# The halo columns of an FFN block: copied from PSUM by VectorE instead of ScalarE

## The diff under test

`halo` is written by VectorE, in front of the first tap of the block, with a semaphore of its own (`halo_done`); ScalarE's `t0_done` counts one step a block instead of two. The wait for `hfix_done` in `taps` moves from the first block pair's end to its beginning, since VectorE now overwrites `halo`.

```diff
+        halo_done = sem("halo_done")
...
             def up(f):                                   # ScalarE
                 act.wait_ge(bank_full[s.bank], s.full)
-                act.activation(out=halo[:, which, g, :], in_=bank(s.bank)[:, 510:512],
-                               func=AF.Copy).then_inc(t0_done, 1)
                 act.activation(out=gv[n % NG][:, which, :], in_=bank(s.bank), func=AF.Identity,
                                scale=pv(q, PV_FW + 3 * ch + 2), bias=pv(q, PV_FB + ch)).then_inc(t0_done, 1)
...
             def hfix_row(f):                             # VectorE
-                    dve.wait_ge(t0_done, 2 * 44 * q)
+                    dve.wait_ge(halo_done, 44 * q)
...
             def taps(f):                                 # VectorE
-                dve.wait_ge(t0_done, 2 * (44 * q + 2 * g + which) + 2)
+                e = 44 * q + 2 * g + which
+                if g == 0 and which == 0:
+                    dve.wait_ge(hfix_done, q + 1)
+                dve.wait_ge(t0_done, e + 1)
+                dve.tensor_copy(out=halo[:, which, g, :], in_=bank(s.bank)[:, 510:512]).then_inc(halo_done, 1)
                 dve.scalar_tensor_tensor(out=dst[:, which, 1:512], in0=bank(s.bank)[:, 0:511],
...
                 dve.wait_ge(tap_done, 5 * n + 2 * which + 2)
+                dve.wait_ge(halo_done, e + 1)
                 if which:
-                    if g == 0:
-                        dve.wait_ge(hfix_done, q + 1)
                     dve.tensor_tensor(out=dst[:, :, 0:2], in0=dst[:, :, 0:2], in1=hfix[:, :, g, :],
```

## The program it belongs to

```python
h = rmsnorm(x, g_ffn[l])
up = causal_dwconv(h @ w_up[l], ffn_conv_w[l], ffn_conv_b[l])   # 3 taps
gate, val = jnp.split(up, 2, axis=-1)
x = x + (jax.nn.silu(gate) * val) @ w_down[l]
```

## The kernel as it stood

| what | value |
|---|---|
| time, median of 3 runs | 2837.74 us (2833.68 to 2844.22) |
| the profiled execution's own time | 2846.9 us |
| span of its slowest core | 2845.3 us (all cores: 2818.9 to 2845.3) |
| TensorE matmuls, busy | 2138.1 us (75%) |
| VectorE, busy | 1622.6 us (57%) |
| ScalarE, busy | 1692.1 us (59%) |
| GpSimd, busy | 581.1 us (20%) |

### Profiler output for the unedited kernel

One profiled execution on the slowest core, in us unless ns is written; L12 is line 12 of the kernel. 1 busy time (PEld: TensorE's weight loads), 2 busy tenths in 40 slices (PEclk: granted clock), 3 DMA queues, 4 the chain that ended last, 5 costly groups with the idle time before them and its releaser, 6 DMA issues.

```text
span 2845.3 us, 36492 instructions; the slowest of 8 cores (2818.9 to 2845.3 us)
## 1 busy us (share of the span) xinstructions
PE 2138.1 (75%) x9312; PEld 855.1 (30%) x9312; DVE 1622.6 (57%) x2301; ACT 1692.1 (59%) x2535; POOL 581.1 (20%) x552
## 2 busy tenths in 40 slices
PE   6568757587778878677777877798777887877786
PEld 2223223232233323223323423243222332322332
DVE  3546742276744757433774477548673576743572
ACT  2535655266775768764465357656677568976461
POOL 0201212022321223221021012211222113322120
PEclk8568888798899989899899989899899998999898
DMA  9978998864324212123422532252213421223443
GB/s 181 138 175 152 176 151 156 198 146 142 90 87 148 104 75 75 41 86 129 158 75 92 197 134 75 76 184 104 104 65 102 137 90 60 70 67 123 148 183 120
DMA packets 54869, 342.39 MB, mean 120 GB/s; under 512 B 6576, under 2 KB 7472, under 8 KB 30256
## 3 DMA queue, kind: packets, MB, share of 16 engines
q1 hardware_dynamic: 51696, 290.77, 30.3%
q0 software_dynamic: 2976, 49.29, 13.5%
HBM read 346.32 MB, written 87.03 MB: 152 GB/s over the span
## 4 chain that ended last, share of the span: by engine, by line
PE 41%; ACT 16%; DVE 15%; issue 13%; DMA 11%; POOL 2%; SPq 1%; DVEq 1%; ACTq 0%; another core or an unknown queue 0%; POOLq 0%
PE ps L884 12%; PE ps L895 9%; PE ps L786 4%; DVE gv L1287 4%; DVE gv L1283 4%; DMA xs<-gv 4%; ACT u L1015 3%; PE ps L868 3%; DMA wb<-s_up 3%; ACT lt L1023 3%; ACT pt L1031 2%; PE ps L761 2%; PE ps L841 2%; PE ps L818 2%; PE ps L837 2%
## 5 line engine op out<-in xcount | busy, mean ns | idle before, releaser
L884 PE MATMUL ps<-h,wb 128*128 128x512 bf16 x2816 | 747.6, 417 | 254.7 <-DVEq L1296 170.9
L1340 POOL TENSOR_SCALAR u<-u 128x1024 f32<-128x1024 f32 (+2 forms) x320 | 321.7, 1005 | 1594.8 <-ACT u L1015 1594.8
L1250 DVE TENSOR_TENSOR at<-u,pt 128x1024 bf16<-128x1024 f32 (+2 forms) x320 | 345.0, 1080 | 375.3 <-ACT pt L1031 351.5
L884 PEld LDWEIGHTS ps<-h,wb 128*128 128x128 bf16 x2816 | 276.9, 104 | 683.4 <-issue 457.6
L1031 ACT ACTIVATE pt<-ps 128x1024 f32<-128x1024 f32 (+2 forms) x320 | 287.0, 897 | 254.5 <-PE ps L841 251.4
L1162 DVE SCALAR_TENSOR_TENSOR acc<-hc,pvec,acc 128x512 f32<-128x512 f32 x480 | 381.1, 842 | 5.7 <-DVE gv L1287 5.7
L1283 DVE SCALAR_TENSOR_TENSOR gv<-ps,pvec,gv 128x511 f32<-128x511 f32 x352 | 262.7, 746 | 135.9 <-ACT gv L1054 119.3
L895 PE MATMUL ps<-actb,wb 128*128 128x512 bf16 x1408 | 330.8, 394 | 12.6 <-POOL actb L1352 12.3
L1352 POOL TENSOR_TENSOR actb<-gv 128x512 bf16<-128x512 f32 x176 | 231.7, 1334 | 519.0 <-ACT gv L1061 320.6
L1023 ACT ACTIVATE lt<-u 128x1024 f16<-128x1024 f32 (+2 forms) x320 | 296.3, 926 | 56.0 <-POOL u L1340 55.5
L1015 ACT ACTIVATE u<-ps 128x1024 f32<-128x1024 f32 (+2 forms) x320 | 284.3, 889 | 4.5 <-PE ps L824 4.5
(11 more groups left out here) (89 smaller groups left out, 1781.0 us busy)
## 6 DMA issues: line engine op xcount, KB each, us to landing
wb<-s_up SPq DMA_DIRECT2D x88, 1024.0 KB, 4.9
wb<-s_down SPq DMA_DIRECT2D x64, 704.0 KB, 4.6
wb<-s_in SPq DMA_DIRECT2D x35, 1024.0 KB, 6.8
s_up<-w_up POOLq DMA_DIRECT2D x22, 1024.0 KB, 18.9
xp<-x SPq DMA_DIRECT2D x8, 2048.0 KB, 17.6
wb<-s_out SPq DMA_DIRECT2D x16, 1024.0 KB, 5.3
xp<-xs SPq DMA_DIRECT2D x8, 2048.0 KB, 9.5
xs<-xp SPq DMA_DIRECT2D x7, 2048.0 KB, 7.1
```

The costliest lines, as they stand in the source:

```text
L884: ins = pe.matmul(bank(s.bank), lhsT=wv[:, k, c:c + 128], rhs=h[:, k, :], start=(k == 0), stop=(k == 7))
L1250: dve.tensor_tensor(out=at[t.n % NA][:, :, t.c0:512], in0=u[t.n % NU][:, :, t.c0:512], in1=pt[t.n % NP][:, :, t.c0:512], op=ALU.mult).then ...
L1340: pool.tensor_scalar(out=ap, in0=ap, scalar1=U_MAX, scalar2=0.0, op0=ALU.min, op1=ALU.max).then_inc(u_ok, 1)
```

## Expected

TensorE, ScalarE and VectorE pass three PSUM banks around, VectorE's two taps mostly holding one longest. VectorE's 18 us less ScalarE's 5 us made 13 us slower: 2851 us, range 2836 to 2868 us.

## Measured

New time over old: 1.0068, so slower.

Over 20 runs each the changed kernel took 2865.51 us (median) against 2855.44 us of the kernel before. The ratio of times is 1.0068, with a 95% interval of 1.0043 to 1.0093: 0.68% slower, 19 us on the 2837.74 us of before. In some runs the granted clock of a die drops, and the time is longer; the medians take in those runs and the ratio leaves them out.

A forecast was written before the change was run, and what follows sets the result against it.

The forecast's parts named there:

- VectorE's term: 352 two-column copies added to VectorE in the FFN's up blocks: 42 us on the engine, 43% seen, so 18 us slower.
- The new waits: VectorE's waits on the copy in each up block: claimed to end long before the second tap is over, no cost.
- The share that is seen: The taps' 228 us on the chain that ended last, of about 526 us: 43% of VectorE's added time counts.
- ScalarE's release: 352 copies taken off ScalarE, each holding it about 0.05 us: 18 us in all, 27% seen, near 5 us given back.
- The rival forecast: VectorE's copies fall into idle time, ScalarE gives back 61.2 us, 16 us seen: 2821 us; unlikely (faster by over 0.5%: 0.10).
- The latency from a full bank to its release: In the up blocks the copy stands between ScalarE's pass and the first tap, so it grows; no size given.

## Review

### Why the forecast was too small

**The main cause.** VectorE runs a block's passes in order, and the change put 0.07 us for the copy and 0.07 us for one more wait into each of 352 blocks. The change as it was made took 1.0068 times the time of before (interval 1.0043 to 1.0093). With VectorE's copy and wait added and ScalarE's copies kept, so nothing but VectorE's load, the kernel took 1.0098 (1.0053 to 1.0142); with the copy kept on VectorE but moved into the idle gap between the two taps, and with a single wait, 0.9997 (0.9956 to 1.0039). One such wait alone, with no copy moved, cost 1.0055 (1.0016 to 1.0093).

**The direction was right, VectorE's term too small.** It was forecast that VectorE's added time outweighs what ScalarE gives back, and by 13 us; it was 19 us. But the forecast held a change within 0.5% to be the likeliest, and it was 0.68%. VectorE's side had been put at 18 us: 42 us on the engine, of which 43% is seen. Measured alone, with ScalarE's copies kept, it was 33.5 us on the cores of dies with an undisturbed clock (2862.3 against 2828.8 us), and 28 us by the ratio of times. Both factors were sized wrongly, and both down. That the changed kernel's median of 2865.51 us lies within the forecast's 2836 to 2868 us is partly luck: the kernel before, in its 20 runs, had a median of 2855.44 us and not the 2837.74 us that the forecast started from.

**The new waits taken as free: the step that failed first.** It was argued that the new waits end long before the second tap is over, so that only the copy counts, at 0.12 us a block. A wait that is already met costs just the same: with four of them after each second tap VectorE's gap there grew from 0.20 to 0.48 us, 0.07 us each. The copy was cheaper than forecast, 0.07 to 0.08 us from its start to the first tap's, though its row says 0.156 us. Together that is 0.135 to 0.14 us, near the 0.12 for the wrong reasons: 48 to 49 us over 352 blocks instead of 42. On the copy the Trainium skill's page "Vector Engine (DVE) Microarchitecture Reference", section 5.2, gives about 75 ns an instruction after queue overlap, beside the time per column. The trace's 0.07 to 0.08 us for two columns agree. On chained operations the page "VectorE: DVE Perf Modes" of the Trainium skill, in its rules for kernel authors, says "Minimize op *count*, not sems". The 0.07 us of a second wait in front of one operation in this trace say that such waits count too.

**The share that is seen: the term most off.** The taps' share on the chain that ended last, 228 of about 526 us or 43%, was taken as the price of a microsecond added to VectorE. Measured as the mean span of the cores of dies with an undisturbed clock, VectorE's copy and wait together, with ScalarE's copies kept, cost 33.5 of some 48 us, or about 70%; one wait a block (24.6 us) cost 22.4 us, or 91%; the copy alone, in front of the first tap and with ScalarE's copy gone, 18.9 of 24.6 us, or 77%; four waits 60.6 of 98.6 us, or 61%. The chain's share of the taps is only the time in which they themselves are on one path. TensorE's wait for VectorE to free a bank rose too, from 176 to 189 us on average of the eight cores; that is 13 us, and by which paths the rest is lost stays open. So does whether the first 0.07 us weighs more than the next: by the ratio of times one wait cost 0.55% and four 1.73%, which is nearly in step.

**ScalarE's release: right to call it small.** About 5 us were forecast, on the ground that the next pass starts 0.05 us after the copy does; over all 352 copies the mean is 0.06 us. With ScalarE's copies taken out and put nowhere the kernel took 0.9959 times the time of before (0.9914 to 1.0004), and the cores of undisturbed dies 2828.7 us against 2828.8; with VectorE's copies present, keeping ScalarE's as well cost 6 us by those cores (33.5 against 27.2 us, on different chips), but nothing by the ratio of times (1.0098 against 1.0104). So some 0 to 6 us by the cores, and no more exact figure is shown. ScalarE's wait for TensorE grew with the change, on average of the eight cores from 372 to 389 us. The rival forecast, that the whole 61.2 us come back and 16 us of them are seen, does not fit the cores of undisturbed dies.

**The latency from a full bank to its release** was named as a further cost and given no price. Within a block the copy nearly cancels, since ScalarE's pass starts a copy sooner and VectorE's tap a copy later. But from ScalarE's first instruction on a block to the freeing of its bank it took 4.75 us before the change and 5.06 after, in the mean of all blocks (4.72 to 4.79 and 5.02 to 5.09 over the eight cores). That is 0.31 us more, over twice what was added to a block, since blocks wait longer for their turn on VectorE. All that was added and cost time stood ahead of a release, so the runs don't tell the price of VectorE's time from that of the later release.

### What to carry to other kernels

Before a small operation is moved to an in-order engine, count its waits as instructions: here a wait long met cost as much as a copy of two columns. Let the operation count up a semaphore that is waited for anyway, and put it where the engine already stands idle for a result of its own; between two dependent passes the kernel came out within some 0.1% of before. And a chain's share is no price for added time: measure the engine by adding a known bit to it.

### What the hardware showed that was not expected

- A wait that is already met, recorded as 21 ns, held VectorE's next instruction back by 0.07 us each: 0.20, 0.27 and 0.48 us of gap with none, one and four added.
- A copy of 2 columns from PSUM is recorded with 0.156 us on VectorE and moves the next pass by 0.07 to 0.08 us; between a pass and another that waits for its result, with 0.10 us of idle time, it moved the second not at all (0.85 us from start to start).
